# RMS norms at two MLP entries in three operations a row, and the first two units of each MLP multiplied feature tile by feature tile

## The chip, the cores and the metric

The kernel runs on one core of one Trainium2 chip. The metric is device time in microseconds (us) for one execution of the whole program, from its first to its last instruction; lower is better.

## The reference, cut to what matters

The program computes two transformer-like blocks of two layers each on one sequence of 512 tokens with 1024 features (and, in the first block's first layer, a context of 256 tokens beside it). Each of the four layers has a mixer (attention, a recurrent scan, and others) and an MLP with a squared ReLU and a hidden width of 4096. Only the way into the MLPs is touched by the change.

```python
def rmsnorm(x, g):                      # first block
    y = x32 * lax.rsqrt(jnp.mean(x32 * x32, axis=-1, keepdims=True) + NORM_EPS)
    return (y * g.astype(F32)).astype(x.dtype)

def sq_relu_mlp(h, w1, w2):
    return jnp.square(jax.nn.relu(h @ w1)) @ w2

x = x + gt2 * sq_relu_mlp(rmsnorm(x, norm2_g[i]) * (1.0 + sc2) + sh2, mlp_w1[i], mlp_w2[i])
# layer 0 also for the context:
xc = xc + cgt2 * sq_relu_mlp(rmsnorm(xc, norm2_g[i]) * (1.0 + csc2) + csh2, mlp_w1[i], mlp_w2[i])

# second block, layers 0 and 1
x = layer_norm(ALPHA * x + mix, ln1_g[l], ln1_b[l])
hdn = jnp.square(jax.nn.relu(x @ ffn_w1[l]))
x = layer_norm(ALPHA * x + hdn @ ffn_w2[l], ln2_g[l], ln2_b[l])
```

## The kernel before

**Layout.** Activations are kept feature-major: 128 features on the partitions, eight such feature tiles (k = 0 to 7) and the tokens along the free dimension. The main sequence is one segment of 512 columns, the context a second one of 256 columns. Only the first MLP (`mlp0`) has both segments; `mlp1` (first block, second layer) and the two MLPs of the second block (`ffn0`, `ffn1`) have the main one alone.

**Products in three passes.** TensorE multiplies in a reduced fp32 format, so every operand is split into a high part and a low remainder, and each product is three matmuls: high by high, low by high, high by low. A weight *unit* is one 128-column slice of a weight panel; ScalarE writes its high part (`act_hi`, tile `whi`, line 246), VectorE subtracts for the low part (`dve_lo`, tile `wlo`, line 253), and `pe_tile` (lines 261 to 263) multiplies it by the activations' parts, feature tile by feature tile, into one PSUM bank. A unit with eight feature tiles is thus 24 matmuls for each segment. Three unit buffers rotate; an `act_hi` waits until the last unit in its buffer has been multiplied. Panels of 1 MB come through a ring of three; the load of a panel waits for the low part of the last unit of the panel three places before.

**The norm at an MLP's entry (class `Norm`, first block).** The sum of squares is accumulated while the stage before still runs, one matmul with ones adds it over the partitions (`total`, line 434), ScalarE turns it into a reciprocal root (`rate`: Ln at line 441, Exp at line 444). Then each feature tile takes four operations: VectorE multiplies x by the rate (`scaled`, line 475), ScalarE applies a scale and a shift, both one value per partition (`shifted`, line 450), ScalarE copies the result to the high part (`high`, line 457, tile `hh`), VectorE subtracts for the low part (`low`, line 482, tile `hl`). `act_step` and `dve_step` write out the order: ScalarE does `shifted(i)` and then `high(i-1)`, VectorE does `scaled(i)` and then `low(i-2)`. Four scratch tiles `nq` rotate. `mlp0_act`/`mlp0_dve` and `mlp1_act`/`mlp1_dve` put the split of the MLP's second unit (`u0 + 1`) behind the second of these steps and that of the third unit further on; the split of the first unit was made in the stage before. The norms of `ffn0` and `ffn1` are layer norms of their own class (`LayerNorm`, lines 3100 to 3121, tiles `xh`, `xl`) with the same four operations a tile; the change leaves them as they are. There the second unit is split in the stage before (`ffn0`) or behind the second norm step (`ffn1`).

**The MLP (class `Mlp`).** A written list of tiles sets TensorE's order: four units of the first matrix, four more, then eight units of the second matrix for the first four, and so on. The first `2 * ns` tiles (ns segments) are sorted by segment: unit 0 and unit 1 for the main segment, then both for the context. Tile t goes to PSUM bank t % 6. In `Mlp.pe` only the tiles of unit 0 wait for the norm's low parts, one feature tile at a time (`norm.parts`): all 24 matmuls of unit 0 stand ahead of the first one of unit 1 in TensorE's queue. ScalarE's and VectorE's part (`Mlp.act`, `Mlp.dve`) applies ReLU, squares and splits each hidden tile, and splits the units ahead; the fourth unit (`u0 + 3`) is split after the first hidden tile has been split (with two segments after the third).

Each engine has its own instruction queue in the order written here; the engines meet only through semaphores.

Of the kernel before, what the change touches and what calls it, by code (L numbers as in the profile page):

```python
# [9 lines left out]
F32 = mybir.dt.float32  # L10
F32R = mybir.dt.float32r
ALU = mybir.AluOpType
ACT = mybir.ActivationFunctionType
AX = mybir.AxisListType
MUL, ADD, SUB, MAX, MIN = ALU.mult, ALU.add, ALU.subtract, ALU.max, ALU.min
# [146 lines left out]
def program(nc, ins, out_d, scratch):  # L162
# [3 lines left out]
    def alloc(stack, shape, dt=F32, name="t"):  # L166
        uid[0] += 1
        return stack.enter_context(nc.sbuf_tensor(f"{name}{uid[0]}", shape, dt))
# [11 lines left out]
    B = [ctx.enter_context(nc.psum_tensor(f"ps{i}", [P, 512], F32)) for i in range(8)]  # L180
# [8 lines left out]
    ADA = alloc(ctx, [P, 2, 6, 8, 2], name="ada")  # L189
    MOD = alloc(ctx, [P, 2, 2, 8, 2], name="mod")  # L190
# [44 lines left out]
    def unit(u):  # L235
        b, stage = UNITS[u][3], PANELS[UNITS[u][0]][1]
        return SPLIT[stage][b]

    def act_hi(e, u):
        p, kc, m, _, held, _ = UNITS[u]  # L240
        w = RW[p % RING][:, :].rearrange("p (k n) -> p k n", k=kc)[:, :, m * P:m * P + P]
        if m == 0:
            e.wait_ge(*w_in[p % RING].at(p))
        if held is not None:
            e.wait_ge(*unit_done[PANELS[UNITS[held][0]][1]].at("unit", held))
        e.activation(unit(u)[0][:, 0:kc, :], w, ACT.Copy).then_inc(*w_hi.up(u))  # L246

    def dve_lo(e, u):
        p, kc, m, _, _, _ = UNITS[u]
        w = RW[p % RING][:, :].rearrange("p (k n) -> p k n", k=kc)[:, :, m * P:m * P + P]  # L250
        hi, lo = unit(u)
        e.wait_ge(*w_hi.at(u))
        e.tensor_tensor(lo[:, 0:kc, :], w, hi[:, 0:kc, :].bitcast(F32), SUB).then_inc(*w_lo.up(u))  # L253

    def pe_tile(e, u, out, x, k0=0, k1=None):
        kc = UNITS[u][1]
        hi, lo = unit(u)
        e.wait_ge(*w_lo.at(u))
        for k in range(k0, kc if k1 is None else k1):
            xh, xl = x(k)  # L260
            e.matmul(out, hi[:, k, :], xh, start=k == 0, stop=False)  # L261
            e.matmul(out, lo[:, k, :], xh, start=False, stop=False)  # L262
            last = e.matmul(out, hi[:, k, :], xl, start=False, stop=k == kc - 1)  # L263
        return last
# [125 lines left out]
    class Norm:  # L390
# [67 lines left out]

        def act_step(self, e, i):

            if i < len(self.steps):
                self.shifted(e, i)
            if i > 0:
                self.high(e, i - 1)

        def scaled(self, e, i):
            s, k = self.steps[i]
# [17 lines left out]
        def dve_step(self, e, i):  # L485

            if i < len(self.steps):
                self.scaled(e, i)
            if i > 1:
                self.low(e, i - 2)  # L490

        def parts(self, e, s, x):

# [25 lines left out]
    for n in range(24):  # L519
        i = n // 3 * 2 + n % 3 if n % 3 < 2 else 16 + n // 3  # L520
# [20 lines left out]
    def hsrc(hi, lo, sg):  # L541
        return lambda k: (hi[:, k, sg[0]:sg[0] + sg[1]], lo[:, k, sg[0]:sg[0] + sg[1]])
# [553 lines left out]
    class Proj:  # L1096
# [18 lines left out]
        def pe(self, e):  # L1115
            ns = len(self.segs)
            for m in range(8):
                for s, sg in enumerate(self.segs):
                    t = m * ns + s
                    if t > 5 and not self.begun:  # L1120
                        e.wait_ge(*self.dv.at("res", t - 6))
                    x = self.src(sg)
                    if self.ready and m == 0:
                        x = self.waited(e, s, x)
                    pe_tile(e, self.u0 + m, self.bank(t)[:, 0:sg[1]], x, 6 if m < self.begun else 0).then_inc(
                        *self.mm.up(*self.key(m, s)))
# [53 lines left out]
    class Mlp:  # L1180
# [39 lines left out]
        def last(self, t):  # L1220
            return self.tiles[t][3] == len(self.segs) - 1

        def pe(self, e):
            for t, (kind, q, m, s, u, f) in enumerate(self.tiles):
                o, n, _ = self.segs[s]
                self.free(e, t - 6)
                if self.bank_read:
                    self.bank_read(e, t)
                if kind == "f":
                    x = hsrc(self.HH, self.HL, self.segs[s])  # L1230
                    if q == 0 and m == 0:
                        x = self.norm.parts(e, s, x)
                else:
                    x = hsrc(*self.HD[q % 2], self.segs[s])
                    if m == 0 and s == 0:
                        e.wait_ge(*self.dv.at("slice", q))
                pe_tile(e, u, B[t % 6][:, 0:n], x).then_inc(*self.mm.up(*self.key(t)))
                if kind == "s" and m == 7 and self.last(t):
                    self.mm.also("slice", q)
                if self.tick and self.last(t):  # L1240
                    self.tick("pe", e, u - self.u0)
# [81 lines left out]
    mlp0 = Mlp("mlp0", res, BOTH, stM, HH0, HL0, lambda m, sg: ADA[:, 0, 5, m, sg[2]:sg[2] + 1], None, ada1_tick, n1)  # L1323
# [10 lines left out]
        mlp0.pe(e)  # L1334

    def mlp0_act(e):
        n1.rate(e, 0)
        for i in range(17):
            n1.act_step(e, i)
            if i == 1:  # L1340
                act_hi(e, mlp0.u0 + 1)
            if i == 4:
                n1.rate(e, 1)
            if i == 10:
                act_hi(e, mlp0.u0 + 2)
        mlp0.act(e)

    def mlp0_dve(e):
        for i in range(18):
            n1.dve_step(e, i)  # L1350
            if i == 1:
                dve_lo(e, mlp0.u0 + 1)
            if i == 11:
                dve_lo(e, mlp0.u0 + 2)
        mlp0.dve(e)
# [1664 lines left out]
    mlp1 = Mlp("mlp1", res, [MAIN], stM, HH1, HL1, lambda m, sg: ADA[:, 1, 5, m, 0:1], None, None, n2, None, (EU, EU + 1))  # L3020
# [5 lines left out]
        mlp1.pe(e)  # L3026

    def mlp1_act(e):
        n2.rate(e, 0)
        for i in range(9):  # L3030
            n2.act_step(e, i)
            if i == 1:
                act_hi(e, mlp1.u0 + 1)
            if i == 5:
                act_hi(e, mlp1.u0 + 2)
        mlp1.act(e)

    def mlp1_dve(e):
        for i in range(10):
            n2.dve_step(e, i)  # L3040
            if i == 1:
                dve_lo(e, mlp1.u0 + 1)
            if i == 6:
                dve_lo(e, mlp1.u0 + 2)
        mlp1.dve(e)
# [1296 lines left out]
    def scalar_program(e):  # L4342
        start_act(e)
        ada0_act(e)
        qkv_act(e)
        att_act(e)
        wo_act(e)
        mlp0_act(e)
        feat_act(e)
        scan_act(e)  # L4350
        read_act(e)
        mlp1_act(e)
        even_act(e)
        ffn0.act(e)
        odd_act(e)
        ffn1.act(e)
# [271 lines left out]
```

## Time and profile before

| what | value |
|---|---|
| median of 3 runs | 3688.85 us (3687.26 to 3701.92) |
| profiled execution, first to last instruction (its own time; the page gives no other) | 3698.0 us |
| TensorE busy | 3431.5 us (93%), 24660 matmuls |
| VectorE busy | 2063.4 us (56%), 3436 instructions |
| ScalarE busy | 1548.3 us (42%), 2910 instructions |
| mean granted TensorE clock | 0.964 of full speed |
| HBM traffic | 98 GB/s over the span |

The four MLP entries lie at about 442 to 473 us (`mlp0`), 1811 to 1840 us (`mlp1`), 2511 to 2547 us (`ffn0`) and 3249 to 3287 us (`ffn1`) of the span. TensorE's matmuls overlap in the records, so a matmul's length is not its share of the time; the distance between two starts is. In a row of the timeline the bracket at the end is the engine's idle time ahead of the instruction and what ended it. A granted clock of 1.00 is 2.4 GHz, 0.50 is 1.2 GHz.

### The profile page before, as it was taken

Reading aid. Unit: us, or ns where it says so; the run is one execution under the profiler, and the core shown is the slowest. Engines: PE = TensorE matmul, PEld = TensorE weight load, DVE = VectorE, ACT = ScalarE, POOL = GpSimd, SP = SyncE. Lnnn points to the kernel's source line nnn. Section 1 sums busy time; section 2 is a strip of 40 time slices with the busy share of each in tenths; the row PEclk is TensorE's granted clock in tenths of the full one; section 3 lists DMA queues with packets and bytes.
Section 4 is the critical chain, followed back from the end, with each engine's and each line's share of the span. In section 5 each row is a group of like instructions: output and inputs, shape, how many; then the busy total and the mean of one; then the engine's idle time right before and its main releaser. Section 6 shows DMA issues by size and latency. Waiting matters only on the chain.

```text
span 3698.0 us, 60085 instructions
## 1 busy us (share of the span) xinstructions
PE 3431.5 (93%) x24660; PEld 2723.4 (74%) x24660; DVE 2063.4 (56%) x3436; ACT 1548.3 (42%) x2910; POOL 222.5 (6%) x424
## 2 busy tenths in 40 slices
PE   7988899999989978788899999999999999999998
PEld 5755788888866767776688887666888667668886
DVE  4477443334476757774554456755444655654446
ACT  5588332222245645555433333534333424443334
POOL 0011000000000014444100000000000000000000
PEclk9999999999999979999999999879999999999999
DMA  5122124321134676653222221111222121112221
GB/s 196 46 92 92 57 103 160 136 92 69 57 114 140 171 192 158 157 136 128 80 99 95 102 102 57 49 63 68 92 103 92 70 76 58 63 69 92 103 91 57
DMA packets 248208, 367.75 MB, mean 99 GB/s; under 512 B 191296, under 2 KB 197312, under 8 KB 213248
## 3 DMA queue, kind: packets, MB, share of 16 engines
q1 hardware_dynamic: 234704, 319.33, 26.5%
q10 hardware_dynamic: 13232, 44.57, 3.7%
q8 instruction: 198, 3.24, 0.4%
q14 instruction: 74, 0.61, 0.1%
HBM read 320.86 MB, written 42.99 MB: 98 GB/s over the span
## 4 chain that ended last, share of the span: by engine, by line
PE 81%; DVE 8%; ACT 6%; issue 3%; DMA 2%; ACTq 0%; SPq 0%; POOL 0%; DVEq 0%
PE ps L261 19%; PE ps L262 19%; PE ps L263 19%; PE ps L1490 1%; PE ps L1492 1%; PE ps L1491 1%; PE ps L921 1%; PE ps L347 1%; DVE wlo L253 1%; PE ps L2346 1%; ACT s L969 1%; PE ps L3080 1%; PE ps L907 1%; PE ps L2356 1%; ACT whi L246 1%
## 5 line engine op out<-in xcount | busy, mean ns | idle before, releaser
L246 ACT ACTIVATE whi<-panel 128x512 fp32r<-128x512 f32 (+1 forms) x517 | 435.3, 842 | 582.5 <-PE ps L263 570.0
L253 DVE TENSOR_TENSOR wlo<-panel,whi 128x512 fp32r<-128x512 f32 (+1 forms) x517 | 495.9, 960 | 228.6 <-ACT whi L246 219.6
L261 PE MATMUL ps<-dh,whi 128*128 128x512 f32 (+1 forms) x1280 | 474.2, 370 | 0.0
L261 PE MATMUL ps<-xh,whi 128*128 128x512 f32 x1088 | 444.0, 408 | 30.8 <-DVE xl L3121 22.0
L262 PE MATMUL ps<-dh,wlo 128*128 128x512 f32 (+1 forms) x1280 | 471.3, 368 | 0.0
L263 PE MATMUL ps<-dl,whi 128*128 128x512 f32 (+1 forms) x1280 | 471.0, 368 | 0.0
L262 PE MATMUL ps<-xh,wlo 128*128 128x512 f32 x1088 | 429.3, 395 | 0.0
L263 PE MATMUL ps<-xl,whi 128*128 128x512 f32 x1088 | 429.1, 394 | 0.0
L261 PE MATMUL ps<-hh,whi 128*128 128x512 f32 (+1 forms) x960 | 353.4, 368 | 21.9 <-DVE hl L482 18.8
L262 PE MATMUL ps<-hh,wlo 128*128 128x512 f32 (+1 forms) x960 | 340.1, 354 | 0.0
L263 PE MATMUL ps<-hl,whi 128*128 128x512 f32 (+1 forms) x960 | 340.0, 354 | 0.0
L1283 DVE TENSOR_TENSOR relu<-relu 128x512 f32<-128x512 f32 (+1 forms) x160 | 102.2, 639 | 367.7 <-ACT relu L1258 367.7
L261 PEld LDWEIGHTS ps<-xh,whi 128*128 128x128 f32 x1088 | 207.7, 191 | 96.4 <-issue 27.0
L261 PEld LDWEIGHTS ps<-dh,whi 128*128 128x128 f32 x1280 | 241.3, 188 | 46.7 <-issue 3.3
L263 PEld LDWEIGHTS ps<-dl,whi 128*128 128x128 f32 x1280 | 241.1, 188 | 40.8
L262 PEld LDWEIGHTS ps<-dh,wlo 128*128 128x128 f32 x1280 | 241.3, 189 | 40.2
L1258 ACT ACTIVATE relu<-ps 128x512 f32<-128x512 f32 (+1 forms) x160 | 88.8, 555 | 427.8 <-PE ps L263 427.8
L262 PEld LDWEIGHTS ps<-xh,wlo 128*128 128x128 f32 x1088 | 208.1, 191 | 46.3 <-issue 5.3
L263 PEld LDWEIGHTS ps<-xl,whi 128*128 128x128 f32 x1088 | 207.5, 191 | 44.6
L261 PEld LDWEIGHTS ps<-hh,whi 128*128 128x128 f32 x960 | 184.0, 192 | 63.0 <-issue 24.5
L262 PEld LDWEIGHTS ps<-hh,wlo 128*128 128x128 f32 x960 | 184.7, 192 | 27.8 <-issue 4.6
L263 PEld LDWEIGHTS ps<-hl,whi 128*128 128x128 f32 x960 | 184.1, 192 | 25.2
(551 smaller groups left out, 5816.0 us busy)
## 6 DMA issues: line engine op xcount, KB each, us to landing
panel<-in_w SPq DMA_DIRECT2D x246, 1024.0 KB, 4.8
late<-s_fe ACTq DMA_DIRECT2D x16, 1024.0 KB, 6.5
late<-s_fe ACTq DMA_DIRECT2D x48, 256.0 KB, 3.3
s_fe<-x SPq DMA_DIRECT2D x24, 256.0 KB, 3.1
late<-s_fe ACTq DMA_DIRECT2D x8, 768.0 KB, 6.3
s_fe<-xx SPq DMA_DIRECT2D x16, 256.0 KB, 2.3
s_fe<-ctx SPq DMA_DIRECT2D x24, 128.0 KB, 2.7
s_ia<-panel SPq DMA_DIRECT2D x24, 128.0 KB, 6.0
```

Source lines behind the costliest of these rows:

```text
L246: e.activation(unit(u)[0][:, 0:kc, :], w, ACT.Copy).then_inc(*w_hi.up(u))
L253: e.tensor_tensor(lo[:, 0:kc, :], w, hi[:, 0:kc, :].bitcast(F32), SUB).then_inc(*w_lo.up(u))
L261: e.matmul(out, hi[:, k, :], xh, start=k == 0, stop=False)
L262: e.matmul(out, lo[:, k, :], xh, start=False, stop=False)
L263: last = e.matmul(out, hi[:, k, :], xl, start=False, stop=k == kc - 1)
L347: i = e.matmul(ada_bank(n)[32 * j:32 * j + 32, 0:256], SCW[:, 2 * k:2 * k + 32], w[:, k * 256:k * 256 + 256], start=k < 4, stop=k > 3)
L907: x = e.transpose(B[4 + t % 2][:, i * P:i * P + P], S4[n % 3][:, i, j * P:j * P + P], ID)
L921: x = e.matmul(B[6][HALF[g % 2], :], VT[:, blocks[j], 64 * g:64 * g + 64], att_pt(n, j)[:, :], start=j == 0, stop=j == len(blocks) - 1)
L969: e.activation(s[:, i, 0:nb * P + 1], s[:, i, 0:nb * P + 1], ACT.Exp, bias=sm[:, i, 1:2], accum_out=sm[:, i, 2:3]).then_inc(*at_ac.up("exp ...
L1258: e.activation(r, B[t % 6][:, 0:n], ACT.Relu).then_inc(*self.ac.up("relu", f))
L1283: e.tensor_tensor(r, r, r, MUL).then_inc(*self.dv.up("sq", f))
L1490: e.matmul(out, hi[:, k, :], xh, start=k == 0, stop=False)
```

## The change

Three things are changed.

1. `Norm.act_step` and `dve_step` make a feature tile in three operations: VectorE multiplies x by the per-partition scale and by the rate in one `scalar_tensor_tensor`; ScalarE adds the per-partition shift and writes the high part directly; VectorE adds the shift again and subtracts the high part in a second `scalar_tensor_tensor`. VectorE now does step i's product and then step i-1's low part (i-2 before). This applies to `mlp0` and `mlp1`, which call these two methods; the first norm of the program calls the old single steps and keeps them.
2. `mlp0` and `mlp1` split the second unit ahead of the rate, and not behind the second norm step; the loops are one step shorter, and `rate(1)` stands after step 3 (after step 4 before).
3. `Mlp.pe` takes the first two units of a segment together (`rows`): for each feature tile the three matmuls of unit 0 and then the three of unit 1, into two banks. This applies to all four MLPs.

```diff
         def act_step(self, e, i):
-            if i < len(self.steps):
-                self.shifted(e, i)
-            if i > 0:
-                self.high(e, i - 1)
+            s, k = self.steps[i]
+            o, n, c = self.segs[s]
+            e.wait_ge(*self.dv.at("mul", s, k))
+            e.activation(self.hi[:, k, o:o + n], self.squares[s][i % 4][:, 0:n], ACT.Identity,
+                         bias=ADA[:, self.layer, 3 * self.which, k, c:c + 1]).then_inc(*self.ac.up("hi", s, k))
...
         def dve_step(self, e, i):
             if i < len(self.steps):
-                self.scaled(e, i)
-            if i > 1:
-                self.low(e, i - 2)
+                s, k = self.steps[i]
+                n, c = self.segs[s][1:]
+                if k == 0:
+                    e.wait_ge(*self.ac.at("r", s))
+                e.wait_ge(*(self.dv.at("lo", *self.steps[i - 4]) if i > 3 else self.dv.at("sum", *self.ended)))
+                e.scalar_tensor_tensor(out=self.squares[s][i % 4][:, 0:n], in0=self.src(k, self.segs[s]),
+                                       scalar=MOD[:, self.layer, self.which, k, c:c + 1], in1=self.sums(s), op0=MUL,
+                                       op1=MUL).then_inc(*self.dv.up("mul", s, k))
+            if i > 0:
+                s, k = self.steps[i - 1]
+                o, n, c = self.segs[s]
+                e.wait_ge(*self.ac.at("hi", s, k))
+                e.scalar_tensor_tensor(out=self.lo[:, k, o:o + n], in0=self.squares[s][(i - 1) % 4][:, 0:n],
+                                       scalar=ADA[:, self.layer, 3 * self.which, k, c:c + 1],
+                                       in1=self.hi[:, k, o:o + n].bitcast(F32), op0=ADD,
+                                       op1=SUB).then_inc(*self.dv.up("lo", s, k))
...
+        def rows(self, e, t):
+            s = self.tiles[t][3]
+            x = hsrc(self.HH, self.HL, self.segs[s])
+            ready = self.norm.parts(e, s, x)
+            for k in range(8):
+                for i in (t, t + 1):
+                    y = pe_tile(e, self.tiles[i][4], B[i % 6][:, 0:self.segs[s][1]], x if i > t else ready, k, k + 1)
+                    if k == 7:
+                        y.then_inc(*self.mm.up(*self.key(i)))
+            for i in (t, t + 1):
+                if self.tick and self.last(i):
+                    self.tick("pe", e, self.tiles[i][4] - self.u0)
+
         def pe(self, e):
+            head = 2 * len(self.segs)
+            for t in range(0, head, 2):
+                self.rows(e, t)
             for t, (kind, q, m, s, u, f) in enumerate(self.tiles):
+                if t < head:
+                    continue
...
                 if kind == "f":
                     x = hsrc(self.HH, self.HL, self.segs[s])
-                    if q == 0 and m == 0:
-                        x = self.norm.parts(e, s, x)
...
     def mlp0_act(e):
+        act_hi(e, mlp0.u0 + 1)
         n1.rate(e, 0)
-        for i in range(17):
+        for i in range(16):
             n1.act_step(e, i)
-            if i == 1:
-                act_hi(e, mlp0.u0 + 1)
-            if i == 4:
+            if i == 3:
                 n1.rate(e, 1)
             if i == 10:
                 act_hi(e, mlp0.u0 + 2)
         mlp0.act(e)
 
     def mlp0_dve(e):
-        for i in range(18):
+        dve_lo(e, mlp0.u0 + 1)
+        for i in range(17):
             n1.dve_step(e, i)
-            if i == 1:
-                dve_lo(e, mlp0.u0 + 1)
             if i == 11:
                 dve_lo(e, mlp0.u0 + 2)
         mlp0.dve(e)
```

`mlp1_act` and `mlp1_dve` are changed in the same way (one segment: loops of 8 and 9 steps, no second rate; the third unit stays behind step 5 on ScalarE and step 6 on VectorE).

## Rows read from the trace of the kernel before

**Rows 1.** Page, part 4: shares by engine of the chain that ended last.
```profile
PE 81%; DVE 8%; ACT 6%; issue 3%; DMA 2%; ACTq 0%; SPq 0%; POOL 0%; DVEq 0%
```
**Rows 2.** Waits, TensorE, whole span: total us, times, longest us.
```profile
PE ps L261 <- DVE xl L3121: 22.0, 23, 4.3
PE ps L261 <- DVE hl L482: 18.8, 12, 7.7
```
**Rows 3.** Timeline, TensorE, entry of mlp0: start, length, engine, line, operation [idle].
```profile
450.77 0.77 PE L261 MATMUL ps<-hh,whi 128*128 128x512 f32 x1 [6.41 <-DVE hl L482]
...
461.41 0.39 PE L261 MATMUL ps<-hh,whi 128*128 128x512 f32 x1
...
466.86 0.28 PE L261 MATMUL ps<-hh,whi 128*128 128x256 f32 x1
```
**Rows 4.** Timeline, ScalarE, entry of mlp0.
```profile
443.07 0.69 ACT L441 ACTIVATE na<-ps,vec 128x512 f32<-128x512 f32 x1
...
447.12 1.04 ACT L246 ACTIVATE whi<-panel 128x1024 fp32r<-128x1024 f32 x1
```
**Rows 5.** Timeline, VectorE, entry of mlp0.
```profile
444.45 1.29 DVE L475 TENSOR_TENSOR nq<-x,na 128x512 f32<-128x512 f32 x2 [0.85 <-ACT na L444]
...
449.94 0.68 DVE L482 TENSOR_TENSOR hl<-nq,hh 128x512 fp32r<-128x512 f32 x1
```
**Rows 6.** Timeline, TensorE, entry of mlp1.
```profile
1822.43 0.77 PE L261 MATMUL ps<-hh,whi 128*128 128x512 f32 x1 [7.74 <-DVE hl L482]
...
1840.36 0.39 PE L261 MATMUL ps<-hh,whi 128*128 128x512 f32 x1
```
**Rows 7.** Timeline, ScalarE, entry of mlp1.
```profile
1814.73 0.69 ACT L441 ACTIVATE na<-ps,vec 128x512 f32<-128x512 f32 x1 [1.94 <-PE ps L434]
```
**Rows 8.** Timeline, VectorE, entry of mlp1.
```profile
1816.12 1.29 DVE L475 TENSOR_TENSOR nq<-x,na 128x512 f32<-128x512 f32 x2 [2.60 <-ACT na L444]
```
**Rows 9.** Timeline, TensorE, entry of ffn0.
```profile
2528.41 0.47 PE L261 MATMUL ps<-xh,whi 128*128 128x512 f32 x1 [1.63 <-DVE xl L3121]
...
2546.46 0.39 PE L261 MATMUL ps<-xh,whi 128*128 128x512 f32 x1
```
**Rows 10.** Timeline, VectorE, entry of ffn0.
```profile
2537.15 1.29 DVE L3121 TENSOR_TENSOR xl<-x,xh 128x512 fp32r<-128x512 f32 x2 [0.80 <-ACT xh L3104]
...
2545.19 1.23 DVE L253 TENSOR_TENSOR wlo<-panel,whi 128x1024 fp32r<-128x1024 f32 x1 [0.26 <-ACT whi L246]
```
**Rows 11.** Timeline, TensorE, entry of ffn1.
```profile
3268.61 0.73 PE L261 MATMUL ps<-xh,whi 128*128 128x512 f32 x1 [4.30 <-DVE xl L3121]
...
3286.67 0.39 PE L261 MATMUL ps<-xh,whi 128*128 128x512 f32 x1
```
**Rows 12.** Windows: stretch, its length, busy (instructions) of each engine, PEclk, DMA.
```profile
451.00:455.00 4.00, 4.00 (x10) 2.42 (x10) 3.62 (x7) 3.83 (x8) 0.00 (x0) 0.50 0.56 231
461.40:466.80 5.40, 5.40 (x25) 4.48 (x24) 4.28 (x10) 4.55 (x11) 0.00 (x0) 1.00 0.00 0
1815.00:1822.40 7.40, 0.00 (x0) 0.00 (x0) 3.83 (x6) 4.71 (x7) 0.00 (x0) 0.50 0.06 7
1822.40:1828.00 5.60, 5.57 (x13) 3.61 (x14) 4.97 (x9) 5.46 (x10) 0.00 (x0) 0.50 0.44 180
3268.60:3272.00 3.40, 3.39 (x8) 2.27 (x9) 3.03 (x6) 3.27 (x7) 0.00 (x0) 0.51 0.72 296
47.40:54.20 6.80, 6.80 (x31) 5.63 (x30) 4.76 (x12) 5.44 (x11) 0.00 (x0) 1.00 0.60 229
```
**Rows 13.** Timeline, VectorE, eight scalar_tensor_tensor in a row elsewhere.
```profile
2921.64 5.39 DVE L3301 SCALAR_TENSOR_TENSOR em<-em,vec,es 128x512 f32<-128x512 f32 x8 [3.95 <-ACT es L3265]
```
**Rows 14.** Groups by form: busy us, mean ns | idle before, releaser.
```profile
L1898 DVE SCALAR_TENSOR_TENSOR mx<-xx,vec,h 128x256 f32<-128x256 f32 x16 | 7.7, 481 | 0.0
```
**Rows 15.** Groups by form, ScalarE: one pointer operand, and both.
```profile
L4204 ACT ACTIVATE s<-s,ns 128x512 f32<-128x512 f32 x16 | 11.4, 714 | 21.6 <-DVE ns L4287 21.6
L450 ACT ACTIVATE nq<-nq,ada,mod 128x512 f32<-128x512 f32 x24 | 19.2, 806 | 7.4 <-DVE nq L475 7.0
```

More of the change, by code:

```diff
@@ L3028, in mlp1_act @@
     def mlp1_act(e):
+        act_hi(e, mlp1.u0 + 1)
         n2.rate(e, 0)
-        for i in range(9):
+        for i in range(8):
             n2.act_step(e, i)
-            if i == 1:
-                act_hi(e, mlp1.u0 + 1)
             if i == 5:
@@ L3038, in mlp1_dve @@
     def mlp1_dve(e):
-        for i in range(10):
+        dve_lo(e, mlp1.u0 + 1)
+        for i in range(9):
             n2.dve_step(e, i)
-            if i == 1:
-                dve_lo(e, mlp1.u0 + 1)
             if i == 6:
```

## The prediction

> **What bounds the kernel now.** I read the chain of waits first: TensorE holds 81% of the chain that ended last, VectorE 8% and ScalarE 6% [rows 1]. So what the change does counts only where TensorE stands still or runs slowly, and where others are on the chain instead of it. Next, TensorE's own waits: 18.8 us in all on `hl`, the last operation of the RMS norms, with one wait of 7.7 us, and 22.0 us on `xl`, the same place of the layer norms [rows 2]. Then the timeline at each entry.
>
> At `mlp0` TensorE idles 6.41 us up to 450.77, then works tile 0 as its `hl` arrive, and starts tile 1, whose 24 matmuls need nothing new, only at 461.41; the first context tile starts at 466.86 [rows 3]. At `mlp1` it idles 7.74 us up to 1822.43, and the third unit starts at 1840.36 [rows 6]. In `ffn0` and `ffn1` the first matmul is at 2528.41 and 3268.61, the third unit at 2546.46 and 3286.67 [rows 9, 11]. So each entry takes 16 to 18 us from the first matmul for 48 matmuls.
>
> The windows give what 48 cost. At full clock 25 stand in 5.40 us, or 24 spacings between 461.41 and 466.86: 0.227 us each. At half clock (1.2 GHz) 13 stand in 5.60 us: 0.43 each [rows 3, 12]. 48 of them in a row thus take 10.9 us, and every microsecond at half clock lets 2.3 pass and not 4.4, which costs 0.47 us: with c us at half clock, 10.9 + 0.47c.
>
> **The change part by part.**
>
> *Split of unit 1 ahead of the rate (`mlp0`, `mlp1`).* It leaves the chain between the second and the third norm step, where ScalarE spends 1.04 us [rows 4] and VectorE, by the same operation elsewhere, 1.23 [rows 10]. At its new place nothing but the rate is queued behind it on ScalarE. In `mlp0` ScalarE comes free at 443.07, just when the Ln starts [rows 4], so the Ln, and all after it, moves back by 1.04 us; the low part fits on VectorE beside Ln and Exp, which took 1.38 us (443.07 to 444.45) [rows 4, 5]. In `mlp1` ScalarE had waited 1.94 us for the ones matmul ahead of the Ln [rows 7], so the split costs nothing there; uncovered it would cost the same 1.04. The buffer it waits for was last read by the stage before, done by then in both. SP's next panel load, which waits for this low part, is issued earlier; no row here has TensorE waiting for a panel.
>
> *Three operations.* The two new VectorE operations do not stand at these lines before. The nearest form, eight `scalar_tensor_tensor` with one pointer in a row, took 5.39 us, or 0.66 us a step and 0.75 for one alone [rows 13]; the old operation took 0.68 [rows 5]. So a feature tile needs 1.33 us of VectorE: bounds 1.2 (two of the old kind, overlapped) and 1.5 (no overlap); I take 1.33, the same form. The shift on ScalarE with one pointer lies between the Ln's 0.69 [rows 4] and the old 0.81 with two pointers; I take 0.71, the one-pointer form [rows 15]. With some 0.04 us of semaphore at each handover, from the first product's start to the first `hl`'s start are 0.75 + 0.04 + 0.71 + 0.04 = 1.54 us. The first matmul then followed `hl`'s start by 0.83 (449.94 to 450.77) [rows 3, 5], now 0.90 as the operation is longer: 2.44 us in all.
>
> First matmul of `mlp0`: 444.45 + 1.04 + 2.44 = 447.93, not 450.77. Of `mlp1`: 1816.12 [rows 8] + 2.44 = 1818.56, not 1822.43.
>
> *Two units together.* No matmul is added or removed. Each k now offers six matmuls, 1.37 us at full clock, against a feed of 1.33. What it adds on TensorE is a check of `hl(k)` ahead of unit 0's three, with the rest of its queue behind it, and of unit 1's `wlo` eight times, which is there before the first `hl` in all four MLPs. Switching banks for each k costs nothing in the one stretch that does it already, the first norm's two units: 31 matmuls in 6.80 us at clock 1.00 [rows 12]. Bounds: nothing, and one restart of 0.1 for each of eight k.
>
> The clock is at 0.50 from 1815.0 on, while TensorE idles, and stays there to 1828.0; it is at 0.50 from 451 to 455 and near 0.50 from 3268.6 to 3272.0, 3.4 us after the first matmul [rows 12]. TensorE still idles over the time of the fall, so both MLPs of the first block start slow; I take c = 5, between 4 and 5.6, and 3.4 for `ffn1`, whose start does not move. `ffn0` was warm at its start and gets denser: c = 0.
>
> - `mlp0`: 447.93 + 10.9 + 2.35 = 461.2, not 466.86: 5.65 us. The feed, 8 x 1.33, is shorter, so TensorE sets the end. The context's tiles follow back to back as before: their norm costs two operations of 0.48 [rows 14] a tile and ends ahead of them.
> - `mlp1`: 1818.56 + 13.25 = 1831.8, not 1840.36: 8.55 us. Unit 2's split, still amid the norm (1.23 us), delays only the last two `hl`; TensorE is behind them.
> - `ffn0`: the norm sets the pace. `hl(6)` and `hl(7)` are written from 2537.15 on [rows 10], the seventh is there at 2537.9, then 12 matmuls, 2.7 us: 2540.65, not 2546.46: 5.8. But the fourth unit's `wlo` ends at 2546.42 [rows 10] and hangs on ScalarE's and VectorE's work, which does not move, while the third unit now ends at 2546.1: 0.35 is waited. Left 5.45.
> - `ffn1`: 3268.61 + 10.9 + 1.6 = 3281.1, not 3286.67; less 0.2 by the same wait: 5.35.
>
> Sum: 5.65 + 8.55 + 5.45 + 5.35 = 25 us. Each lands at the start of a long stretch that TensorE bounds, so it lasts. The profiled execution took 3698.0 us, 9 above the median and within the three runs (3687.26 to 3701.92); the gains are differences within it and I take them off the median: 3688.85 - 25 = 3664.
>
> **Rivals.**
>
> *A new wait takes part of it.* TensorE reaches the fourth unit earlier, and its split comes after the first hidden tile's ReLU, square and copy, queued behind the norm on ScalarE and VectorE. For: the 0.35 us above. Against: `mlp1`'s norm ends about 3 us before TensorE. If the split slips by 3 us in the three one-segment MLPs, 9 us go: 3673.
>
> *The clock stays up.* TensorE's idle stretches at `mlp0` and `mlp1` shrink to about 3.5 and 4 us. With c = 0 the feed bounds: seven steps of 1.33 and six matmuls, 10.7 us, and in `mlp1` 1.2 more: 8.2 + 10.0 + 5.45 + 5.35 = 29 us, 3660. Against: the clock is at 0.50 by 1815.0, right after the ones matmul, whatever comes at 1818.6 [rows 12].
>
> *The clock stays down (slower).* Matmuls that come in bursts of six with a wait between them, into two banks by turns, may hold the clock at 1.2 GHz over the whole stretch: 48 x 0.43 = 20.6 us. `mlp0` would then end at 468.5 (+1.7), `mlp1` at 1839.2 (-1.2), `ffn0` at 2549.0 (+2.5), `ffn1` at 3289.2 (+2.5): 5.5 us slower than before, 3694. It decides where c passes 17 us in `mlp0` and 15 in the other block. Against: the first norm's stretch [rows 12], and TensorE has more to do for each `hl` than before. The Trainium skill speaks for this rival: "TensorE: Matmul & The Clock Gate", section "A second HAM failure mode: psum-queue depth-cycling", says that cycling through PSUM banks with short idle gaps makes the clock swing between its levels. By that rule, the trace disagrees in the only stretch of this form, which stays at 1.00.
>
> **How the numbers follow.** Forecast (20 to 27 us off) 0.76, new wait 0.10, clock up 0.08, clock down 0.04, anything else 0.02. Bounds of the forecast: no overlap on VectorE, 0.81 on ScalarE, c = 6 and restarts give 20 us; with c = 0 they give 29. That is 3660 to 3669. The runs before spread over 14.7 us, so a median can lie 7 off; 3653 to 3677 takes this in and the first two rivals. A measurement of this kernel tells 0.5% (18.4 us) from no change: under 3670.4 counts as faster. The forecast lies 6 us below that line, so some of it and all of the new wait fall into "same": faster 0.79, same 0.18, slower 0.03.
>
> **What would show it.** First matmul of `mlp0` near 447.9, and of `mlp1` 3.9 us sooner after its rate's ones matmul; `scalar_tensor_tensor` of about 0.75 us and activations of about 0.71 in place of the four operations; six matmuls per k, alternating banks; the second half clock stretch within `ffn0`'s and `ffn1`'s entries gone; TensorE's waits on `hl` and `xl` down from 18.8 and 22.0 us. Wrong if the third unit's start moves by less than 4 us in any MLP, if `wlo` shows as a TensorE wait of over 1 us at the fourth unit, or if later stages idle more by what the entries gained.

## The result, and the profile after

The changed kernel takes 3683.32 us (median of 10 runs, 3668.12 to 3688.64), beside 3698.62 us for the kernel before over 10 runs (3687.26 to 3715.53). The ratio is 0.9948, with a 95% interval of 0.9933 to 0.9964: 19 us faster, between 13 and 25 (the two medians alone differ by 15). Forecast were 25 us off 3688.85, so 3664, with 3677 as the upper end of the range. Two things are to be explained: the kernel before is slower over more runs than its first three were, and 25 us of work went from the entries while the time fell by less.

The profiled execution took 3677.98 us (span 3676.2). Part 4 of the page, the shares of the chain that ended last, is as before but for 1% of DMA [rows 1]; TensorE's waits on `hl` and `xl` have shrunk from 40.8 to 23.1 us together [rows 2]:

```profile
PE 81%; DVE 8%; ACT 6%; issue 3%; DMA 1%; ACTq 0%; SPq 0%; POOL 0%; DVEq 0%
```
```profile
PE ps L261 <- DVE xl L3148: 15.8, 13, 4.3
...
PE ps L261 <- DVE hl L501: 7.3, 2, 3.9
```

TensorE's timeline at the four entries; `mlp0` (ones matmul, first matmul, first context tile), `mlp1`, `ffn0` and `ffn1` (first matmul, third unit), and in `ffn0` also the fourth unit at 2536.70. These answer to [rows 3, 6, 9, 11]:

```profile
439.80 1.02 PE L434 MATMUL ps<-na,cst 128*128 128x512 f32 x2
...
445.60 0.76 PE L261 MATMUL ps<-hh,whi 128*128 128x512 f32 x1 [3.45 <-DVE hl L501]
...
459.00 0.28 PE L261 MATMUL ps<-hh,whi 128*128 128x256 f32 x1
...
1818.41 0.77 PE L261 MATMUL ps<-hh,whi 128*128 128x512 f32 x1 [3.86 <-DVE hl L501]
...
1831.47 0.39 PE L261 MATMUL ps<-hh,whi 128*128 128x512 f32 x1
...
2518.55 0.47 PE L261 MATMUL ps<-xh,whi 128*128 128x512 f32 x1 [1.62 <-DVE xl L3148]
...
2530.95 0.39 PE L261 MATMUL ps<-xh,whi 128*128 128x512 f32 x1
...
2536.17 0.39 PE L263 MATMUL ps<-xl,whi 128*128 128x512 f32 x1
2536.70 0.47 PE L261 MATMUL ps<-xh,whi 128*128 128x512 f32 x1
...
3253.45 0.77 PE L261 MATMUL ps<-xh,whi 128*128 128x512 f32 x1 [4.30 <-DVE xl L3148]
...
3265.89 0.39 PE L261 MATMUL ps<-xh,whi 128*128 128x512 f32 x1
```

From the first matmul to the first context tile in `mlp0` are 13.40 us (16.09 before), to the third unit 13.06, 12.40 and 12.44 in the other three (17.93, 18.05 and 18.06 before). ScalarE's and VectorE's timelines at `mlp0` and `mlp1` (and VectorE's in `ffn0`), for [rows 4, 5, 7, 8, 10]:

```profile
440.85 1.04 ACT L246 ACTIVATE whi<-panel 128x1024 fp32r<-128x1024 f32 x1
441.79 0.67 ACT L441 ACTIVATE na<-ps,vec 128x512 f32<-128x512 f32 x1
...
1814.59 0.69 ACT L441 ACTIVATE na<-ps,vec 128x512 f32<-128x512 f32 x1 [1.00 <-PE ps L434]
```
```profile
441.92 1.23 DVE L253 TENSOR_TENSOR wlo<-panel,whi 128x1024 fp32r<-128x1024 f32 x1 [0.52 <-ACT whi L246]
443.15 1.42 DVE L494 SCALAR_TENSOR_TENSOR nq<-x,mod,na 128x512 f32<-128x512 f32 x2
444.70 0.75 DVE L501 SCALAR_TENSOR_TENSOR hl<-nq,ada,hh 128x512 fp32r<-128x512 f32 x1
...
1815.97 1.41 DVE L494 SCALAR_TENSOR_TENSOR nq<-x,mod,na 128x512 f32<-128x512 f32 x2 [1.12 <-ACT na L444]
...
2535.33 1.23 DVE L253 TENSOR_TENSOR wlo<-panel,whi 128x1024 fp32r<-128x1024 f32 x1 [0.26 <-ACT whi L246]
```

In `mlp0` the Ln now stands behind the split's high part on ScalarE: it starts 1.99 us after the ones matmul, 1.06 before; in `mlp1` ScalarE still waits 1.00 for the ones matmul, and the first matmul comes 3.9 us sooner after it than before. The groups by form give the three new operations, the windows the clock (PEclk, the third number from the end) behind each first matmul, for [rows 12]:

```profile
L501 DVE SCALAR_TENSOR_TENSOR hl<-nq,ada,hh 128x512 fp32r<-128x512 f32 x16 | 11.9, 745 | 0.4
...
L494 DVE SCALAR_TENSOR_TENSOR nq<-x,mod,na 128x512 f32<-128x512 f32 x16 | 11.7, 745 | 1.1 <-ACT na L444 1.1
...
L464 ACT ACTIVATE hh<-nq,ada 128x512 fp32r<-128x512 f32 x16 | 11.4, 721 | 8.9 <-DVE nq L494 8.9
```
```profile
445.60:450.60 5.00, 5.00 (x12) 3.94 (x13) 5.00 (x8) 3.31 (x6) 0.00 (x0) 0.50 0.34 143
451.00:455.00 4.00, 4.00 (x19) 3.27 (x18) 4.00 (x8) 2.07 (x4) 0.00 (x0) 1.00 0.00 0
...
1818.40:1823.00 4.60, 4.59 (x11) 3.64 (x12) 4.60 (x8) 2.23 (x4) 0.00 (x0) 0.51 0.12 50
1823.20:1828.00 4.80, 4.80 (x23) 3.97 (x22) 4.67 (x7) 2.75 (x4) 0.00 (x0) 1.00 0.00 0
2518.50:2535.00 16.50, 15.46 (x66) 12.33 (x67) 11.97 (x18) 14.25 (x24) 0.00 (x0) 1.00 0.00 0
3253.40:3256.40 3.00, 2.95 (x7) 2.40 (x8) 2.80 (x5) 2.86 (x6) 0.00 (x0) 0.50 0.80 328
```

For the rest I cut each trace at the same matmuls, counted from the first. *Entry* is the time from the start of the last matmul of the stage ahead to the start of the third unit (in `mlp0` its main segment). The *sparse* stretches are three stages that the change does not touch and in which TensorE often waits: from `mlp0`'s end to the scan (985 to 1290 us of before), the scan and its output product (1290 to 1811), and from `mlp1`'s dense part to the product ahead of `ffn0` (2170 to 2511). In us, worked out from the starts of matmuls in the traces:

| kernel (profiles) | mlp0 | mlp1 | ffn0 | ffn1 | behind mlp0 | scan | behind mlp1 |
|---|---|---|---|---|---|---|---|
| before, 1st | 31.8 | 29.4 | 35.3 | 38.0 | 304.9 | 521.1 | 341.2 |
| before, 2nd to 5th | 31.8 | 29.3 to 29.5 | 35.3 (one 33.8) | 38.0 | 311.6, 305.6, 305.5, 305.5 | 527.3 to 529.9 | 338.4, 343.7, 328.7, 334.6 |
| after, 1st | 26.2 | 20.7 | 29.7 | 32.4 | 308.4 | 525.4 | 340.2 |
| after, 2nd to 4th | 26.0 | 20.4 to 21.5 | 29.7 | 32.4 to 32.6 | 310.0, 310.1, 310.0 | 528.8, 527.7, 533.9 | 328.8, 331.0, 340.2 |
| order alone (2) | 29.2 | 24.2, 24.3 | 29.7 | 32.4 | 310.2, 310.2 | 530.8, 527.2 | 330.9, 331.1 |
| norm and split alone | 27.9 | 23.8 | 35.3 | 37.9 | 305.6 | 534.7 | 333.5 |
| three operations alone | 29.1 | 25.8 | 35.2 | 38.0 | 310.5 | 524.6 | 328.6 |
| split alone | 29.8 | 26.8 | 35.3 | 38.0 | 307.2 | 526.6 | 328.4 |

The dense parts of the MLPs behind the third unit are equal to 0.01 us in all (511.19 in `mlp0`, 329.57 to the cut in `mlp1`); only in `ffn0` and `ffn1` do they grow, by 0.40 and 0.2 to 0.4 us, in the kernels of the table that have TensorE's new order. In the one profile with 33.8 the clock does not fall in `ffn0`'s entry; in the other four of before it does.

### The profile page after: what moved, and what is told of

Same layout as the page of the kernel before. It is cut to its first block, busy times and chain, and to the rows that moved or that the text cites. A ratio compares the mean times of both kernels' runs of the same rounds, so it can differ in the third digit from the quotient of the medians.

```text
span 3676.2 us, 60096 instructions
## 1 busy us (share of the span) xinstructions
PE 3425.0 (93%) x24660; PEld 2725.9 (74%) x24660; DVE 2063.3 (56%) x3436; ACT 1534.8 (42%) x2886; POOL 222.4 (6%) x424
## 4 chain that ended last, share of the span: by engine, by line
PE 81%; DVE 8%; ACT 6%; issue 3%; DMA 1%; ACTq 0%; SPq 0%; POOL 0%; DVEq 0%
PE ps L261 19%; PE ps L262 19%; PE ps L263 19%; PE ps L1519 1%; PE ps L1521 1%; PE ps L1520 1%; PE ps L935 1%; PE ps L347 1%; DVE wlo L253 1%; PE ps L2375 1%; ACT s L983 1%; PE ps L3107 1%; PE ps L2385 1%; PE ps L921 1%; PE ps L3433 1%
## 5 line engine op out<-in xcount | busy, mean ns | idle before, releaser
L263 PEld LDWEIGHTS ps<-dl,whi 128*128 128x128 f32 x1280 | 241.1, 188 | 40.8
```

## The experiments

**The same two kernels again.** No edit.

> The kernel before, unchanged, profiled once more. Two theories of the difference between the 25 us that the four entries give in the two profiles and the 19 us (13 to 25) of the runs. SCATTER: the entries give 25 us every time, and the stretch from the end of mlp0 to the entry of mlp1 (about 1339 us, most of it the scan stage) varies from one execution to the next by some 8 us whatever the kernel; then this profile's stretch differs from the first one's by anything up to 8 us, while its four entries agree within 1 us, and the kernel timed against itself gives a ratio of 1 within 0.3%. GIVE-BACK: the stretch has a fixed length for each kernel, 6 to 8 us longer after the change; then this profile repeats the first one's length within 2 us.

> The changed kernel, unchanged, profiled once more. SCATTER: the four entries again start their third unit 5.7, 8.7, 5.3 and 5.2 us earlier relative to the work before them (sum 25, within 1 us each but for the length of the half clock, which may shift mlp0 and mlp1 by 1.5), and the stretch between mlp0 and mlp1 differs from the first profile's by several us. GIVE-BACK: that stretch is again 6 to 8 us longer than in the kernel before, within 2 us. Both: a ratio near 0.994.

Measured beside 30 runs of before with a median of 3700.85: before once more 3702.53 (ratio 0.9997, 0.9983 to 1.0012), after 3683.02 (0.9949, 0.9929 to 0.9968). Over 67 runs of before, 15 of them from a later comparison, the median is 3700.1, so the median of three that the forecast started from lay 11 us low. That the untouched stretches differ by 7 us between two profiles of the same kernel (table) spoke for scatter.

**The order alone, and the norm alone.** The first keeps only the third part of the change, the second only the first two:

```
# order alone: Norm.act_step/dve_step and the mlp0/mlp1 loops as before, in Mlp.pe
+            for t in range(0, head, 2):
+                self.rows(e, t)
...
# norm and split alone: Mlp.pe as before, in mlp0_act, mlp0_dve, mlp1_act, mlp1_dve
+        act_hi(e, mlp0.u0 + 1)
         n1.rate(e, 0)
...
```

> Only the tile-by-tile order of the first two units; norms in four operations and splits where they were. First matmuls at mlp0 and mlp1 as before. If TensorE's own work sets the end (my step): mlp0 gains 2.8 us (450.77 + 13.3 against 466.86), mlp1 4.6, ffn0 5.3, ffn1 5.2, in all 18 us. Rival: the old norm feeds too slowly for six matmuls a tile; then mlp0 and mlp1 give under 2 us each and the sum is under 14.

> Only the three operations and the early split; unit 0 whole ahead of unit 1. First matmul of mlp0 2.8 us and of mlp1 3.9 us earlier, as with the whole change. Unit 0 then goes at the pace of the norm, 1.33 us a feature tile, and unit 1 follows with 5.45 us: the third unit starts 3.5 us earlier in mlp0 and 5.2 in mlp1, nothing in ffn0 and ffn1: 8.7 us in all. Rival: the clock, with three matmuls per 1.33 us, stays low for longer and the gain is under 6 us.

Order alone 3681.32 (0.9950, 0.9931 to 0.9969), norm alone 3693.66 (0.9980, 0.9961 to 0.9998). By the table the order takes 2.6, 5.2, 5.6 and 5.6 us from the entries, 18.2 with the 0.8 given back (18 expected); the norm 3.9 and 5.6, so 9.5 (8.7 expected), and nothing in the second block. The parts sum to more than the whole (24.8), since each shortens the same stretch at `mlp0` and `mlp1`. But in the time the whole change was no faster than the order alone, where the entries say 6.6 more.

**Chance, or paid back?** The same kernels side by side, no edit.

> The changed kernel once more, beside the tile-by-tile order alone on the same chip. The four entries gained 24 to 25 us in both profiles of it, but the medians fell by 17 to 18 us. SCATTER (the rest of the program varies by several us from run to run and this was chance): 24 to 25 us faster than before, about 3676, and 6 to 7 us faster than the order alone. GIVE-BACK (some 6 us of the gain are paid back in untouched stretches by a lower clock whenever norm and order are changed together): 17 to 20 us faster, about 3682, level with the order alone, and a mean granted clock that is no higher than before's although 8 us less of half clock stand at the entries.

> The tile-by-tile order alone once more (norm in four operations, unit 1 split behind the second step). Its entries gained 18.3 us in the profile. SCATTER: 18 us faster than before, about 3682.5, and 6 to 7 slower than the whole change. GIVE-BACK: 18 us faster too, but level with the whole change, and a mean clock above it by 0.002 or more.

After 3683.58 (0.9952, 0.9933 to 0.9970), the order alone 3675.19 (0.9933, 0.9914 to 0.9952), before 3696.76. So the third comparison of the whole change gives 18 us again (11 to 25), and the order alone was ahead of it, where SCATTER had put it 6 to 7 us behind. The mean granted clock over all runs, 0.963 for after, 0.964 for before and 0.967 for the order alone, is as GIVE-BACK had it. Where the gain goes was still open.

**Does the entry set what a later stretch costs?** The traces gave a lead. With the whole change or the order alone TensorE's clock rises for the last time 526.2 to 526.4 us ahead of `mlp0`'s end, in the kernel before 528.4 to 528.9. Everything between is dense and of fixed length. Then comes the sparse stretch, and its falls of the clock stand at other places in the two families. The test adds work in `mlp0`'s dense part, so that the distance becomes before's again:

```
+                if len(self.segs) == 2 and t == 10:
+                    e.wait_ge(*w_lo.at(u))
+                    for _ in range(11):
+                        e.matmul(B[t % 6][:, 0:n], unit(u)[0][:, 0, :], x(0)[0], start=True, stop=True)
                 pe_tile(e, u, B[t % 6][:, 0:n], x).then_inc(*self.mm.up(*self.key(t)))
```

> The change, and eleven matmuls more (2.5 us of work thrown away) on TensorE in the dense middle of mlp0, long after its entry. In five profiles with the tile-by-tile order the clock rises 526.2 to 526.3 us ahead of mlp0's end, and the sparse stretch behind it, which the change leaves alone, takes 308.4 to 310.2 us, with falls of the clock at one set of places. With the old order the rise lies 528.2 to 528.9 ahead, the falls stand elsewhere, and the stretch takes 304.9, 305.6 and once 311.6. PHASE (where the clock falls in a sparse stretch hangs on how far that stretch lies behind the last rise; so an entry that was made shorter is paid back or rewarded later): the rise now lies 528.8 us ahead, the falls stand where the old order had them, and the stretch takes 305 to 306 us, 4 to 5 less than with the change alone, in spite of the added work. SCATTER (each stretch falls as it happens): 308 to 310 as in the five. A mere loss of 2.5 us in all is what SCATTER expects of the time, and no more than that either way.

The entry is the change's (26.0), the dense part takes 513.7 for 511.2, and the rise stands 528.8 us ahead of the end. The stretch behind takes 305.00 us, where PHASE had 305 to 306 and SCATTER 308 to 310. It is one profile. The windows show the falls. Each fence has the 3.5 us from 530 to 526.5 ahead of `mlp0`'s end (the rise stands in them where PEclk is above 0.50, behind them where it is 0.50), two places behind that end where falls stand after the change, and the whole stretch; `mlp0` ends at 983.9, 981.7 and 983.2. First the change with the added work, then the change (its fourth profile), then before (its fifth):

```profile
453.90:457.40 3.50, 3.50 (x14) 2.78 (x14) 3.50 (x7) 1.80 (x4) 0.00 (x0) 0.84 0.00 0
...
1050.90:1058.90 8.00, 5.68 (x19) 4.22 (x18) 7.06 (x11) 4.86 (x8) 0.00 (x0) 0.80 0.24 99
...
1251.90:1277.90 26.00, 24.26 (x113) 17.34 (x112) 21.69 (x34) 16.03 (x27) 0.00 (x0) 1.00 0.95 223
983.90:1288.90 305.00, 278.16 (x1274) 210.61 (x1273) 211.90 (x327) 161.35 (x251) 0.00 (x0) 0.97 0.47 134
```
```profile
451.70:455.20 3.50, 3.50 (x9) 2.68 (x9) 3.50 (x6) 2.37 (x5) 0.00 (x0) 0.50 0.14 56
...
1048.70:1056.70 8.00, 5.96 (x17) 4.16 (x16) 7.04 (x11) 4.87 (x8) 0.00 (x0) 0.57 0.24 99
...
1249.70:1275.70 26.00, 23.84 (x98) 17.46 (x99) 20.99 (x33) 16.45 (x26) 0.00 (x0) 0.87 0.86 203
981.70:1291.80 310.10, 282.99 (x1276) 213.61 (x1274) 211.98 (x327) 161.25 (x251) 0.00 (x0) 0.95 0.47 132
```
```profile
453.20:456.70 3.50, 2.79 (x8) 1.55 (x8) 2.76 (x5) 3.37 (x7) 0.00 (x0) 0.80 0.00 0
...
1050.20:1058.20 8.00, 5.69 (x25) 4.31 (x24) 7.05 (x11) 4.85 (x8) 0.00 (x0) 1.00 0.24 98
...
1251.20:1277.20 26.00, 24.26 (x115) 17.66 (x114) 21.68 (x33) 16.01 (x26) 0.00 (x0) 1.00 0.95 223
983.20:1288.70 305.50, 278.40 (x1274) 210.21 (x1272) 211.97 (x327) 161.29 (x251) 0.00 (x0) 0.97 0.48 134
```

At 0.57 in the second window and 0.87 in the third the change's TensorE runs at half clock where before's does not. The added work removes the late falls and shortens the early one: some 17 us of the stretch lie at half clock, as in four of the five profiles of before, and 27 to 31 with the change. TensorE idles the same 27 us in all three, so it is the slower clock, and not a wait, that makes the change's stretch longer. Not every fall stands where before has it, as PHASE had said: the first does (51.3 us behind the end, 51.4 to 51.8 in before), the later ones are at 71.8 and 160.6, where before has one at 157.2 to 157.6 (and in its second profile three more). The three operations alone, further down, bear it out from the other side: TensorE's order is the old one, but the clock happens to rise 526.2 us ahead, and the stretch takes 310.5. But the place of the rise alone does not fix the length. Norm and split alone, with the rise 528.3 us ahead, took 305.6, and before's second profile, with 528.5, took 311.6; the split alone, with 530.1, took 307.2. With TensorE kept at work at the entry (below) the clock does not fall there at all, the last rise lies 610.2 us ahead, and the stretch took 308.2 twice. So moving `mlp0`'s end against the clock's last rise moves the falls; what on the chip ties them together is not shown. In all the added work did not help: 3684.07 (0.9955, 0.9938 to 0.9971), level with the change, while its profile has 534.4 us in the scan and 342.9 behind `mlp1`.

**More profiles of both.** No edit.

> The kernel before, one profile, for the lengths of its sparse stretches (before: 304.9 and 311.6 us behind mlp0, 521.1 and 528.2 in the scan, 341.2 and 338.4 behind mlp1; with the change: 308.4 to 310.1, 525.4 to 528.8, and 340.2, 328.8, 331.0, 340.2). PHASE: a rise of the clock 528.9 us ahead of mlp0's end goes with 305 us behind it, one of 528.4 with 311.6, and over three such profiles the mean of all sparse stretches together comes out 5 to 6 us shorter than with the change. NO PAYBACK: the mean is the change's, within 2 us.

> One more profile of the kernel before, for the same lengths: behind mlp0 305 us where the clock rises 528.9 us ahead of mlp0's end, 311.6 where it rises 528.4 ahead.

> A third profile of the kernel before, for the same lengths: behind mlp0 305 us where the clock rises 528.9 us ahead of mlp0's end, 311.6 where it rises 528.4 ahead.

> The changed kernel, one more profile. PHASE: the clock rises 526.2 to 526.3 us ahead of mlp0's end once more, the falls behind mlp0 stand 50.5, 67.5, 159.7 and 269 us behind its end, and the stretch takes 308.4 to 310.2 us. Entries as in the three profiles before: 26.0 to 26.2, 20.4 to 21.5, 29.7 and 32.4 us.

The four single times are 3704.78, 3693.64, 3698.30 and 3692.88 us. Behind `mlp0` before took 305.6, 305.5 and 305.5, with the rise 528.9, 528.9 and 528.6 ahead; the change took 310.0, the rise 526.4 ahead, falls where they were expected. The sum over the sparse stretches was forecast 5 to 6 us shorter for before by PHASE, and equal within 2 by NO PAYBACK; over all profiles of the two it is 2.8 shorter, between the two. The means (five profiles against four) are 306.6 and 309.6 behind `mlp0`, 526.8 and 528.9 in the scan, 337.3 and 335.1 behind `mlp1`; the last two scatter by 3 to 6 us (one standard deviation), so only the first difference is told from chance, by places of falls as well as by length. One stretch more differs, and it lies ahead of everything that was changed: from the first matmul to `mlp0`'s entry before took 427.1 to 430.8 us, the change 428.7 and three times 432.5 to 433.4, in the mean 3.4 longer. No instruction of it is edited, and over all eighteen profiles it goes from 426.1 to 433.4 (426.1 also with the change and both additions further down), so I take it for chance; in these profiles it hides as much as is paid back behind `mlp0`.

**The norm's two parts.** Three operations alone, the split amid the norm as before; and the split alone, with four operations:

```
# three operations alone: in mlp0_act (and mlp0_dve, mlp1_act, mlp1_dve), Mlp.pe as before
         n1.rate(e, 0)
         for i in range(16):
             n1.act_step(e, i)
+            if i == 1:
+                act_hi(e, mlp0.u0 + 1)
...
# split alone: in mlp0_act, with the old act_step
+        act_hi(e, mlp0.u0 + 1)
         n1.rate(e, 0)
         for i in range(17):
             n1.act_step(e, i)
...
```

> The norm in three operations alone: the second unit's split stays amid the norm, and TensorE's order is the old one. The first low part no longer stands behind that split, so the first matmul of mlp0 comes 3.9 us earlier than before; then unit 0 is fed at 1.33 a tile with one gap of 1.2, and unit 1 follows: entries shorter by about 3.3 us at mlp0 and 4.4 at mlp1 (norm with split: 3.9 and 5.7). RIVAL, the split was what held the first low parts back: under 2 us at each.

> The second unit's split ahead of the rate alone, norm in four operations, old order on TensorE. It leaves the chain (1.23 us) but moves the rate of mlp0 back by 1.04: entries shorter by 0.2 us at mlp0 and 1.2 at mlp1. RIVAL, the split was what held the first low parts back: 3 us or more at each.

One run each: 3688.91 and 3688.38 us. Three operations alone take 2.7 and 3.6 us from the two entries (3.3 and 4.4 expected), the split alone 2.0 and 2.6 (0.2 and 1.2 expected). The first matmul of `mlp0` comes 3.9 us earlier with the three operations alone, as expected. So I had overvalued the three operations and undervalued the split. VectorE's timeline of the order alone, where the split is at its old place, shows it as it was; the next fence is the split alone:

```profile
439.92 1.29 DVE L475 TENSOR_TENSOR nq<-x,na 128x512 f32<-128x512 f32 x2 [0.85 <-ACT na L444]
443.65 1.23 DVE L253 TENSOR_TENSOR wlo<-panel,whi 128x1024 fp32r<-128x1024 f32 x1 [2.45 <-ACT whi L246]
444.80 0.69 DVE L475 TENSOR_TENSOR nq<-x,na 128x512 f32<-128x512 f32 x1
445.40 0.69 DVE L482 TENSOR_TENSOR hl<-nq,hh 128x512 fp32r<-128x512 f32 x1
```
```profile
442.58 1.23 DVE L253 TENSOR_TENSOR wlo<-panel,whi 128x1024 fp32r<-128x1024 f32 x1 [0.52 <-ACT whi L246]
443.81 1.89 DVE L475 TENSOR_TENSOR nq<-x,na 128x512 f32<-128x512 f32 x3
446.61 0.69 DVE L482 TENSOR_TENSOR hl<-nq,hh 128x512 fp32r<-128x512 f32 x1 [0.90 <-ACT hh L457]
```

With the split amid the norm VectorE idles 2.45 us for the high part, then takes 1.2 for the low part, and the first `hl` starts 5.48 us after the first product. With the split ahead it is 2.80. So it cost 2.7 us there, not one engine's 1.23; less the 1.04 by which the rate moves back, that is 1.6 of the 2.0 at `mlp0`.

**Two additions to the change.** The first splits `ffn1`'s second unit ahead of the rate as well; the second keeps TensorE at work in its idle time; the last has both.

```
# ffn1: in class Ffn, act (and dve with dve_lo)
+            if self.l:
+                act_hi(e, self.f0 + 1)
             self.n1.act_rate(e)
...
-                if k == 1 and self.l:
-                    act_hi(e, self.f0 + 1)
# kept at work: in mlp0_pe (mlp1_pe: four, after rd_dv "res" 5)
         n1.total(e, 1)
+        e.wait_ge(*wo_dv.at("res", 11))
+        for _ in range(3):
+            e.matmul(B[5][:, :], ONES, CST[:, 0:4, :].rearrange("p a b -> p (a b)"), start=True, stop=True)
         mlp0.pe(e)
```

> The change, and the split of ffn1's second unit moved ahead of the rate as the change does for mlp0 and mlp1. If the split in the middle of the norm is what holds ffn1's first low parts back and lets the clock fall: the first matmul of ffn1 comes 2 to 3.3 us earlier, the entry takes about 30 us and not 32.4, as ffn0's does, 2.5 us in all. If the first low parts hang on the statistics instead: no change of the first matmul, under 0.5 us.

> The change, and three matmuls with ones (four at mlp1) into a bank that nobody reads, while TensorE stands idle at the entries of mlp0 and mlp1. If the half clock at the start of both comes from that idleness: clock 1.00 from the first real matmul on, and the entries shorter by 0.47 x 5 = 2.3 us each, bounded by the norm's feed of 1.33 a tile: 2 to 2.5 us each, 4 to 5 in all. If the clock falls whatever stands there for so short: entries as before, and up to 1 us longer where the extra matmuls run into the first real one.

> The change with both additions: TensorE kept at work while it stands idle at the entries of mlp0 and mlp1, and ffn1's second unit split ahead of the rate. ADDITIVE: entries of 24.6, 19.5 and 29.7 us at mlp0, mlp1 and ffn1, 1.5, 1.1 and 2.7 less than the change alone: 5 us faster than it, 24 faster than before, about 3676. PHASE: the entries as said, but the total anywhere from 3668 to 3682, since the sparse stretches behind them fall otherwise.

The split: `ffn1`'s entry takes 29.7 for 32.4 us, as forecast (3681.61; 0.9942, 0.9922 to 0.9963). TensorE's timeline: its idle time ahead of the first matmul falls from 4.30 to 1.62 us, and the clock no longer falls there.

```profile
3256.11 0.47 PE L261 MATMUL ps<-xh,whi 128*128 128x512 f32 x1 [1.62 <-DVE xl L3148]
```

Kept at work: the entries take 24.6 and 19.5 us, 1.4 and 1.3 less (2 to 2.5 each were expected). The windows hold the clock at 1.00; the timeline shows what bounds `mlp0` now, a context tile that waits for its norm (each throwaway matmul stands as two records, so the first six are three):

```profile
441.00:456.00 15.00, 14.10 (x56) 10.39 (x57) 14.36 (x24) 9.84 (x17) 0.00 (x0) 1.00 0.19 70
1818.00:1832.00 14.00, 12.94 (x49) 8.78 (x48) 12.43 (x18) 7.88 (x11) 0.00 (x0) 1.00 0.21 75
```
```profile
441.57 2.74 PE L1367 MATMUL ps<-cst 128*128 128x512 f32 x6
445.18 0.47 PE L261 MATMUL ps<-hh,whi 128*128 128x512 f32 x1 [0.87 <-DVE hl L501]
...
458.92 0.35 PE L261 MATMUL ps<-hh,whi 128*128 128x256 f32 x1 [0.42 <-DVE hl L501]
```

Its time is 3674.32 (0.9930, 0.9908 to 0.9952); in its one profile `ffn1`'s entry took 33.7 us; the clock stands at 0.50 there for 6.8 us, in the change alone for 3.4. Both together: 3666.64 us (3662.26 to 3671.69, 5 runs), 0.9911 of before (0.9892 to 0.9930), the fastest of all, 33 us below the runs of before beside it by the ratio (26 to 40). Entries of 24.6, 19.5, 29.7 and 29.7 us are as ADDITIVE forecast them and account for about 30 of the 33. The total lies below both forecasts (about 3676, and 3668 to 3682).

## Why the prediction was wrong, by its steps

**The sum of the entries was right.** Forecast 5.65, 8.55, 5.45 and 5.35, together 25 us; measured, from the means of the profiles in the table (the one 33.8 left out, the 0.4 of the dense parts of `ffn0` and `ffn1` counted), 5.8, 8.6, 5.2 and 5.2, together 24.8. Step by step: the first matmul of `mlp0` comes 5.80 us after the ones matmul (5.92 forecast), 0.90 after `hl` starts (0.90); the new operations take 0.745 and 0.72 us (0.75 and 0.71), at 0.66 a step; in the first profile half clock lasts 5.1 us behind the first matmul in `mlp0`, 4.5 in `mlp1` and 3.0 in `ffn1` (5, 5 and 3.4), with none in `ffn0` and, as forecast, no second fall in `ffn1`; matmuls that change banks at each feature tile start every 0.227 us at full clock, so a switch costs nothing to be seen. The fourth unit of `ffn0` waits for its `wlo`, which ends at 2536.56, and starts 0.30 us late (0.35). Pricing the norm and the split along one chain gave the right sum, although priced by themselves, as the runs with one part alone show, the split was undervalued and the three operations overvalued.

**The rivals.** *A new wait* took 0.4 us in `ffn0` and `ffn1`, not 9. *The clock stays up* did not happen by itself; the run that forced it shows its worth, 1.4 and 1.3 us. *The clock stays down* is refuted: with two banks by turns TensorE runs at 1.00 from 451 and 1823 us on and through all of `ffn0`'s entry, where it also waits 0.98 us for one `xl`. The rule on cycling through banks in the Trainium skill ("TensorE: Matmul & The Clock Gate", "A second HAM failure mode: psum-queue depth-cycling") is not borne out by these stretches.

**The base failed.** "I take them off the median: 3688.85" put the start 11 us under what 67 runs give (3700.1). The profiled execution itself, at 3698.0 of span, was the better witness; it was set aside as 9 above the median. The low median was chance: two of its three runs are among the seven fastest of all 86 of before. Off 3700 the same 25 us give 3675, and the measured 3683 lies 8 above that, not 19.

**"Each lands at the start of a long stretch that TensorE bounds, so it lasts" failed behind `mlp0`.** The dense part kept the gain to 0.01 us. But the clock's rise moved with the entry, and with it the places of the falls in the sparse stretch behind: 309.6 us for 306.6 in the mean, 310.0 for 305.5 typically. So 3 to 4.5 of the 5.8 us gained at `mlp0` are paid back some 600 to 800 us later, shown by the profile that restored the distance with added work and got 305.0 back, and by the three operations alone from the other side. The prediction had named it as a sign of being wrong, "if later stages idle more by what the entries gained"; TensorE does not idle more there, it runs slower. That leaves 20 to 22 us; the three comparisons gave 19, 19 and 18 by their ratios, each with about 6 either way in its interval. All 26 runs of the change against all 86 of before have means of 3682.2 and 3700.0, so 17.8 us, with about 3 either way.

**What stays open.** The last 2 to 4 us are hardly more than these intervals, and the scan and the stretch behind `mlp1` vary by 9 and 15 us between profiles of one kernel; whether the change shifts their mix was not settled. Nor was why the order alone, which has the same 310.2 us behind `mlp0`, lost nothing in the time: its two profiles had 331 us behind `mlp1`, which is among the short ones.

## What to carry to other kernels

Price an entry by the chain from the last sum to the first operand and by the matmuls that can run without the next one; that was right to 0.2 us here in the sum. But a gain at one place is not yet a gain of the program while sparse stages follow: here the falls of the clock in one of them moved with the time at which TensorE had last come back to speed, and took more than half of one entry's gain back. Take the base from as many runs as there are, and the profiled one among them.

## What was not expected of the hardware

- Half a microsecond of shift went with 12 us. Behind `mlp1` six profiles of six kernels whose first fall stands 85.4 to 85.9 us behind the cut take 328.4 to 328.8 us; three with the change's entry whose first fall stands at 85.1 take 340.2 each. The place alone does not tell the length: with before's entry falls at 84.9 and 85.1 gave 334.6 to 343.7 us, with the order alone one at 84.6 to 84.9 gave 331 twice.
- The clock did not have to fall at the entries: with throwaway matmuls from 441.57 and from 1817.96 us on it stayed at 1.00 over a wait that without them ended at 0.50.
